# Projection stage of a hybrid attention and retention layer: new order of the first four blocks, one inverse root for queries and keys of a block, later transposes, other order of transfers

## The diff under test

The first four blocks go through q, then k, then v, with norm and transpose of blocks 2 and 3 between the q steps, of block 4 ahead of the k steps and of block 5 ahead of the v steps. A new step `roots` holds ln, exp and the scaling; in blocks 4 to 16 one `roots` serves q and k of a block, on 16 columns. `qktr` is split into `qtr` and `ktr`, both through PSUM bank 6; bank 7 joins the banks of the projections. In blocks 4 to 16 the norm runs three blocks ahead. Four more buffers for x lie in the space of two later weights. The loads of the k and v weights wait for x of block 2, loads of x of blocks 4 to 7 wait for the first half of the k weight, and the tables and the state are loaded behind x of block 16.

```diff
@@ -152,34 +152,69 @@
     def bank(self, kind):
         n = self.nbank[kind]
         self.nbank[kind] += 1
-        return 2 + n % 4 if kind == "p" else 6 + n % 2
+        return (2, 3, 4, 5, 7)[n % 5] if kind == "p" else 6 + n % 2
 
     def projections(self):
+
+
+        def project(b, what):
+            self.add("proj", b, what, self.bank("p"))
+            if what != "v":
+                self.add("roots", b, what, self.proj_bank(b, "q"), self.proj_bank(b, "k"))
+
+        def rows(b, ahead):
+            if b + ahead <= 16:
+                self.add("norm", b + ahead)
+
+        def turned(b):
+            if b <= 16:
+                self.add("xtr", b, b % 2)
+
+        for b in range(2):
+            self.add("norm", b)
+        for b in range(2):
+            turned(b)
+        project(0, "q")
+        project(1, "q")
+        for b in (2, 3):
+            self.add("norm", b)
+            turned(b)
+            project(b, "q")
+            self.add("qtr", b - 2)
+        self.add("norm", 4)
+        turned(4)
         for b in range(4):
-            self.add("norm", b)
-        for b in range(3):
-            self.add("xtr", b, b % 2)
-        for b in range(3):
+            project(b, "k")
+            if b < 2:
+                self.add("qtr", b + 2)
+            if b:
+                self.add("ktr", b - 1)
+        self.add("norm", 5)
+        turned(5)
+        for b in range(4):
+            project(b, "v")
+            if b == 1:
+                self.add("ktr", 3)
+        self.add("norm", 6)
+        for b in range(4, 17):
             self.add("proj", b, "q", self.bank("p"))
-        self.add("xtr", 3, 1)
-        for b in range(3):
             self.add("proj", b, "k", self.bank("p"))
-        self.add("norm", 4)
-        self.add("xtr", 4, 0)
-        for b in range(3):
-            self.add("proj", b, "v", self.bank("p"))
-            self.add("qktr", b)
-        for b in range(3, 17):
-            if b + 2 <= 16:
-                self.add("norm", b + 2)
-            self.add("proj", b, "q", self.bank("p"))
-            if b > 3:
-                self.add("qktr", b - 1)
-            self.add("proj", b, "k", self.bank("p"))
-            if b + 2 <= 16:
-                self.add("xtr", b + 2, b % 2)
-            self.add("proj", b, "v", self.bank("p"))
-        self.add("qktr", 16)
+            if b > 4:
+                self.add("qtr", b - 1)
+            rows(b, 3)
+            self.add("roots", b, "qk", self.proj_bank(b, "q"), self.proj_bank(b, "k"))
+            turned(b + 2)
+            if b > 4:
+                self.add("ktr", b - 1)
+            project(b, "v")
+        self.add("qtr", 16)
+        self.add("ktr", 16)
+
+    def proj_bank(self, b, what):
+
+        for s in self.steps:
+            if s[0:3] == ("proj", b, what):
+                return s[3]
...
+    xin += [WB[:, 8192 + 2048 * i:10240 + 2048 * i].bitcast(F32) for i in range(4)]
...
+    ss8 = ar.take(32, F32).rearrange("p (n g) -> p n g", n=2)
+    rs8 = ar.take(32, F32).rearrange("p (n g) -> p n g", n=2)
+
+    def x_slot(b):
+
+        return xin[b if b < 8 else b % 4]
...
-        def qktr(b):
+        def qtr(b):
             nt = blk_info(b)[1]
             take(6, "qT", b)
             e.wait_ge(*at("qn", b))
@@ -652,10 +692,13 @@
                 ins = e.transpose(out=banks_bf[6][:, h * 128:h * 128 + nt], in_=qnb[b % 3][0:nt, h * 128:(h + 1) * 128],
                                   identity=ident[0:nt, 0:nt])
             ins.then_inc(up("qk_tr", "q_tr", b), 1)
-            take(7, "kT", b)
+
+        def ktr(b):
+            nt = blk_info(b)[1]
+            take(6, "kT", b)
             e.wait_ge(*at("knb", b))
             for h in range(4):
-                ins = e.transpose(out=banks_bf[7][:, h * 128:h * 128 + nt], in_=knb[b % 3][0:nt, h * 128:(h + 1) * 128],
+                ins = e.transpose(out=banks_bf[6][:, h * 128:h * 128 + nt], in_=knb[b % 3][0:nt, h * 128:(h + 1) * 128],
                                   identity=ident[0:nt, 0:nt])
             ins.then_inc(up("qk_tr", "k_tr", b), 1)
...
-                e.wait_ge(*at("ss8", n - 2))
-            e.activation(out=sq[n % 2][0:nt, :], in_=banks[bk][0:nt, :], func=AF.Square).then_inc(up("sq", "sq", n), 1)
-            e.wait_ge(*at("ss8", n))
-
-            eps, mean = (epscol[0:nt, 1:2], 1.0) if what == "q" else (epscol[0:nt, 0:1], 1.0 / 64)
-            e.activation(out=rs8[0:nt, n % 4, :], in_=ss8[0:nt, n % 4, :], func=AF.Ln, bias=eps, scale=mean
-                         ).then_inc(up("rs8", "rs8_ln", n), 1)
-            e.wait_ge(*at("rs8_ln", n))
-            e.activation(out=rs8[0:nt, n % 4, :], in_=rs8[0:nt, n % 4, :], func=AF.Exp, scale=-0.5
-                         ).then_inc(up("rs8", "rs8", n), 1)
-
-        def qktr(b):
+                e.wait_ge(*at("ss8", *sq_order[n - 2]))
+            e.activation(out=sq[n % 2][0:nt, :], in_=banks[bk][0:nt, :], func=AF.Square).then_inc(up("sq", "sq", b, what), 1)
+
+        def roots(b, what, bq, bkk):
+            nt = blk_info(b)[1]
+            own = root_cols[what]
+            e.wait_ge(*at("ss8", b, what[-1]))
+            e.activation(out=rs8[0:nt, b % 2, own], in_=ss8[0:nt, b % 2, own], func=AF.Ln, bias=epscol[0:nt, 0:1],
+                         scale=1.0 / 64).then_inc(up("rs8", "rs8_ln", b, what), 1)
+            e.wait_ge(*at("rs8_ln", b, what))
+            e.activation(out=rs8[0:nt, b % 2, own], in_=rs8[0:nt, b % 2, own], func=AF.Exp, scale=-0.5
+                         ).then_inc(up("rs8", "rs8", b, what), 1)
+
...
             n = state["sq"]
             state["sq"] += 1
-            e.wait_ge(*at("sq", n))
-            e.tensor_reduce(out=ss8[0:nt, n % 4, :], in_=sq[n % 2][0:nt, :].rearrange("p (g d) -> p g d", g=8), axis=AX.X,
-                            op=ALU.add).then_inc(up("ss8", "ss8", n), 1)
-            e.wait_ge(*at("rs8", n))
-            scale = rs8[0:nt, n % 4, :].unsqueeze(2).to_broadcast([nt, 8, 64])
-            src = banks[bk][0:nt, :].rearrange("p (g d) -> p g d", g=8)
-            if what == "q":
-                if b >= 3:
-                    e.wait_ge(*at("q_tr", b - 3))
-                e.tensor_tensor(out=qnb[b % 3][0:nt, :].rearrange("p (g d) -> p g d", g=8), in0=src, in1=scale, op=ALU.mult
-                                ).then_inc(up("qn", "qn", b), 1)
-            else:
-                if b:
-                    e.wait_ge(*at("kob", b - 1))
-                e.tensor_tensor(out=knf[0:nt, :].rearrange("p (g d) -> p g d", g=8), in0=src, in1=scale, op=ALU.mult
-                                ).then_inc(up("knf", "knf", b), 1)
-
-        def qktr(b):
+            e.wait_ge(*at("sq", b, what))
+            e.tensor_reduce(out=ss8[0:nt, b % 2, root_cols[what]], in_=sq[n % 2][0:nt, :].rearrange("p (g d) -> p g d", g=8),
+                            axis=AX.X, op=ALU.add).then_inc(up("ss8", "ss8", b, what), 1)
+
+        def roots(b, what, bq, bkk):
+            nt = blk_info(b)[1]
+            e.wait_ge(*at("rs8", b, what))
+            for one in what:
+                scale = rs8[0:nt, b % 2, root_cols[one]].unsqueeze(2).to_broadcast([nt, 8, 64])
+                src = banks[bq if one == "q" else bkk][0:nt, :].rearrange("p (g d) -> p g d", g=8)
+                if one == "q":
+                    if b >= 3:
+                        e.wait_ge(*at("q_tr", b - 3))
+                    e.tensor_tensor(out=qnb[b % 3][0:nt, :].rearrange("p (g d) -> p g d", g=8), in0=src, in1=scale,
+                                    op=ALU.mult).then_inc(up("qn", "qn", b), 1)
+                else:
+                    if b:
+                        e.wait_ge(*at("kob", b - 1))
+                    e.tensor_tensor(out=knf[0:nt, :].rearrange("p (g d) -> p g d", g=8), in0=src, in1=scale, op=ALU.mult
+                                    ).then_inc(up("knf", "knf", b), 1)
+
...
+                e.tensor_scalar(out=qkg[:, 0:1], in0=qkg[:, 0:1], scalar1=0.125, scalar2=None, op0=ALU.mult
+                                ).then_inc(up("setup", "q_gain"), 1)
+                e.wait_ge(*at("q_gain"))
...
         for i, (what, Wt) in enumerate((("q", Wq), ("k", Wk), ("v", Wv))):
+            if what == "k":
+                e.wait_ge(*at("xin", 2))
...
+                    if what == "rv":
+                        e.wait_ge(*at("xnb", 7))
...
+        def roots(b, what, bq, bkk):
+            if what != "q":
+                keys_out(b, blk_info(b)[1])
...
-            e.dma_start(out=xin[b % 4][0:nt, :], in_=rows(x_p, x_s, b)).then_inc(up("xin%d" % (b % 4), "xin", b, by=16), 16)
+            slot = b if b < 8 else b % 4
+            e.dma_start(out=x_slot(b)[0:nt, :], in_=rows(x_p, x_s, b)).then_inc(up("xin%d" % slot, "xin", b, by=16), 16)
...
-        tables = [(Dtab[:].rearrange("p h c -> p (h c)"), c_D), (zeta, c_zeta), (epsx, c_epsx)]
-        for i, (dst, src) in enumerate(tables):
-            key = ("tables",) if i == len(tables) - 1 else ("table", i)
```

(70 more changed lines are left out.)

## The program it belongs to

```python
def rmsnorm(x, g=None):
    xf = x.astype(jnp.float32)
    y = xf * lax.rsqrt(jnp.mean(xf * xf, axis=-1, keepdims=True) + EPS)
    if g is not None:
        y = y * g.astype(jnp.float32)
    return y.astype(x.dtype)
...
def layer_inputs(x, norm_g, w_in, b_gate, qn_g, kn_g):
    B, T = x.shape[0], x.shape[1]
    h = rmsnorm(x, norm_g) @ w_in
    qa, ka, va, za, qb, kb, vb, zb, ga, gb = jnp.split(h, _split_points(), axis=-1)
    qa = rmsnorm(qa.reshape(B, T, H_A, 2, DK_A), qn_g)
    ka = rmsnorm(ka.reshape(B, T, H_A, 2, DK_A), kn_g)
    va = va.reshape(B, T, H_A, DV_A)
...
```

## Baseline

| | |
|---|---|
| time, median of 3 runs | 874.54 us (872.03 to 920.47) |
| the profiled execution's own time | 872.65 us |
| its span, slowest core | 870.9 us |
| PE, DVE, ACT, POOL busy over the span | 83%, 41%, 45%, 31% |
| mean granted TensorE clock of the cores | 0.960 to 0.968 |
| first matmul of a projection starts at | 26.76 us |
| first matmul that is not of the projection stage (L622, `za`) starts at | 166.06 us |
| PE, DVE, ACT busy from 100 to 120 us | 16.96, 13.12, 11.37 us |
| DMA engines busy, 0 to 10, 10 to 20, 20 to 30, 30 to 40, 40 to 50 us | 0.70, 1.01, 1.02, 0.87, 0.20 |
| granted clock from 40 to 50 us; from 50 to 60 us | 0.67; 0.98 |

### Its profile

One profiled execution on the slowest core, in us unless ns is written; L12 is line 12 of the kernel. 1 busy time (PEld: TensorE's weight loads), 2 busy tenths in 40 slices (PEclk: granted clock), 3 DMA queues, 4 the chain that ended last, 5 costly groups with the idle time before them and its releaser, 6 DMA issues.

```text
span 870.9 us, 17380 instructions; the slowest of 8 cores (865.2 to 870.9 us)
## 1 busy us (share of the span) xinstructions
PE 724.2 (83%) x5366; PEld 400.5 (46%) x5366; DVE 353.0 (41%) x984; ACT 394.0 (45%) x762; POOL 273.8 (31%) x779
## 2 busy tenths in 40 slices
PE   0678888889888787898887868878799999999996
PEld 0234444345454444555454435444344444566643
DVE  2446666314344343544454354344422223322232
ACT  2345565466565556566465645644332220233300
POOL 1125444504262523425161134322622220122200
PEclk9989999999999999899799998989999999999999
DMA  8836886364040404404040030000593007400047
GB/s 185 208 105 139 215 184 147 96 75 59 5 50 1 50 3 49 49 2 50 1 50 1 2 56 1 2 1 1 117 166 70 0 1 242 134 1 2 1 121 254
DMA packets 42121, 63.03 MB, mean 72 GB/s; under 512 B 20144, under 2 KB 26416, under 8 KB 40624
## 3 DMA queue, kind: packets, MB, share of 16 engines
q0 software_dynamic: 24432, 25.33, 21.2%
q1 hardware_dynamic: 17600, 36.60, 13.1%
HBM read 69.29 MB, written 17.83 MB: 100 GB/s over the span
## 4 chain that ended last, share of the span: by engine, by line
PE 46%; issue 15%; DVE 11%; POOL 11%; ACT 9%; DMA 5%; POOLq 1%; DVEq 1%; SPq 0%; ACTq 0%
PE psall L622 10%; PE psall L867 7%; PE psall L852 6%; PE psall L846 6%; PE psall L878 4%; PE psall L717 4%; DMA KVQ<-x_p 3%; DVE OAB L1106 2%; PE psall L676 2%; DMA OAB<-x_p 2%; POOL smalls L1451 2%; POOL smalls L1445 2%; POOL smalls L1443 2%; POOL smalls L1447 2%; ACT TMP L909 2%
## 5 line engine op out<-in xcount | busy, mean ns | idle before, releaser
L965 ACT ACTIVATE TMP<-psall,btab 128x768 bf16<-128x768 f32 (+2 forms) x204 | 163.9, 829 | 93.8 <-PE psall L676 53.8
L622 PE MATMUL psall<-WB,XNT 128*128 128x512 bf16 (+1 forms) x408 | 103.8, 400 | 13.0 <-DVE TMP L1183 7.2
L717 PE MATMUL psall<-KVQ,TMP 128*128 128x129 bf16 x1088 | 98.4, 225 | 17.7 <-ACT TMP L965 16.6
L643 PE MATMUL psall<-WA,XNT 128*128 128x512 bf16 (+1 forms) x408 | 97.3, 391 | 0.0
L1341 DVE SCALAR_TENSOR_TENSOR TMP<-TMP,psall 128x512 f32<-128x512 f32 (+2 forms) x80 | 47.2, 594 | 118.5 <-PE psall L867 67.8
L717 PEld LDWEIGHTS psall<-KVQ,TMP 128*128 128x128 bf16 x1088 | 71.3, 99 | 47.3 <-issue 38.5
L1535 POOL TENSOR_TENSOR KVQ<-TMP 128x512 bf16<-128x512 f32 (+2 forms) x40 | 43.1, 1078 | 153.1 <-DVE TMP L1341 153.1
L1035 ACT ACTIVATE TMP<-psall,smalls 128x512 f32<-128x512 f32 (+2 forms) x40 | 24.5, 614 | 112.6 <-PE psall L846 112.6
L676 PE MATMUL psall<-KVQ 64*128 64x384 bf16 (+2 forms) x408 | 67.0, 325 | 0.0
L622 PEld LDWEIGHTS psall<-WB,XNT 128*128 128x128 bf16 (+1 forms) x408 | 38.5, 102 | 58.3 <-issue 24.8
L878 PE MATMUL psall<-WA,KVQ 128*128 128x512 bf16 (+1 forms) x272 | 60.8, 386 | 2.5 <-POOL KVQ L1535 2.5
(11 more groups left out here) (150 smaller groups left out, 1173.9 us busy)
## 6 DMA issues: line engine op xcount, KB each, us to landing
OAB<-x_p SPq DMA_DIRECT2D x16, 512.0 KB, 8.2
KVQ<-x_p SPq DMA_DIRECT2D x16, 512.0 KB, 5.3
WB<-w_in POOLq DMA_DIRECT2D x7, 1024.0 KB, 13.6
y_p<-KVQ SPq DMA_DIRECT2D x24, 256.0 KB, 3.4
k_p<-TMP SPq DMA_DIRECT2D x16, 256.0 KB, 2.6
v_p<-TMP SPq DMA_DIRECT2D x16, 256.0 KB, 3.2
WA<-ck POOLq DMA_DIRECT2D x8, 512.0 KB, 7.9
WA<-cv POOLq DMA_DIRECT2D x32, 128.0 KB, 7.7
```

The lines of the kernel that those rows point to most:

```text
L622: ins = e.matmul(banks[bk][0:nt, :], lhsT=XNT[:, kc_, c0:c0 + nt], rhs=Wt[:, kc_, :], start=(kc_ == 0), stop=(kc_ == 7))
L643: ins = e.matmul(banks[bk][0:nt, :], lhsT=XNT[:, c, c0:c0 + nt], rhs=Wt[:, c, :], start=(c == 0), stop=(c == 7))
L717: ins = e.matmul(banks[4 + c][:, qi * 129:(qi + 1) * 129], lhsT=p[:, c * 384 + qi * 128:c * 384 + (qi + 1) * 128], rhs=V[:, j - 1, h, 0:12 ...
L965: ins = e.activation(out=p[:, 0:768].rearrange("p (c n) -> p c n", c=2)[:, :, c0:nq], in_=two[:, :, c0:nq], func=AF.Exp, bias=btab[:, col: ...
```

## Expected

It took the kernel, where the change acts, to be bound by ping-pong between in-order engines, not by one engine or, after the start, transfers. Sum: 874.5 + 10 (start) - 2 (block 4) = 882.5, likeliest 882 us, range 866 to 893.

## Measured

The edit cost 2.9% of the run time.

The changed kernel takes 907.11 us (median of 4 runs, 898.52 to 943.32) against 874.71 us of the kernel before. Two of these four runs (913.34 and 943.32) were slowed by a lower granted clock on some cores, as single runs of most kernels here are, so every ratio and every later time of a kernel is taken from the other runs alone. Of these the changed kernel has 898.1, 898.52 and 900.88 us, and the ratio to the kernel before is 1.029, 95% interval 1.025 to 1.033: it is about 25 us slower. The profiled execution took 900.88 us (872.65 before).

A forecast was written before the change was run, and what follows sets the result against it.

The forecast's parts named there:

- a chain at the start: Blocks 0 to 3: ScalarE takes norms 2 to 4 only after earlier q roots; keys start some 29 us after the first projection.
- a wait at a shared PSUM bank in the later blocks: Blocks 4 to 16: ktr shares bank 6 with qtr; TensorE waits for square, sum and copy, 2.2 us in a block's sum.
- the cost of the start: Before block 4: it starts near 73 us instead of 62.5, 10 us lost.
- a turn: Start, projection to projection: projection 1.8, square to exp 2.2, norm 2.0, scaling 1.3 to 1.5, transposes and copy 1.5: about 9 us.
- the key steps: Start, after the q steps: bank 6 shared in turn, a 2.2 us root each, then norm 5: add 21 us.
- the values: Start, v projections after the key steps and norm 5: add 8 us.
- The first projection: Start: begins at 13 to 17 us instead of 26.8, with the k and v weights held back.
- Blocks 4 to 16: Projection stage: 3.6 + 2.2 + 0.2 + 1.8 = 7.8 us a block, as before, despite one ln and exp pair fewer.
- Block 4, which was to save 2 us: First block after the start: the only one without a ktr, so it alone saves 2 us.
- The strongest way to the other side: Block 4 no later, short bank 6 wait, blocks at 6.7 us: 13 back, 861 us; faster by over 2% 0.07.
- the end move one for one with the stage: Projection stage to kernel end: its gain or loss moves the end equally, since the middle behind is mostly TensorE.

## Review

### Why the prediction was wrong

The forecast was 882 us, 866 to 893, and the kernel takes about 899 (1.029 of the time before). The direction was right, and so were the two mechanisms that decide it, a chain at the start and a wait at a shared PSUM bank in the later blocks; the cost of the start was put at less than half of what it is.

- **Main cause: in the first four blocks each norm stands behind the root of the block before, in the in-order queue of ScalarE.** Projection, square, sum, root (ln and exp), norm, scaling, transposes and copy become one chain from one projection to the next, and TensorE idles 4.8 to 5.7 us ahead of the transposes of each of blocks 2 to 5. With only these four norms, of blocks 2 to 5, moved one projection earlier the kernel took 880.3 us, and with the whole old order of the start 879.0 us, where the changed kernel takes about 899. The prediction had this mechanism. That ScalarE and VectorE take their work strictly in order is also what the Trainium skill says ("TensorE: Matmul & The Clock Gate", Architectural detail: the array is 16× 32×32, not 1× 128×128). The traces agree: ScalarE stood idle for 7.21 us ahead of the square of q2 (the queries of block 2) at 33.62 us, and began the norm of block 3 only at 35.61, right after the root's exp at 35.49; moved ahead in the list, the same norm began at 26.39 us with no wait for data.
- **What failed: the size of the terms of the start.** The prediction put a turn, from one projection to the next, at 9 us, with a projection of 1.8 us as seen at full clock. Measured were 11.5 us (29.90 to 41.38) and 10.4 (41.38 to 51.74), since 8 matmuls took 3.57 us and a group of transposes 1.01 instead of 0.61; with matmuls that nothing reads in the idle stretches and the clock at 1.00 the first of these turns took 9.4 us, close to the forecast. Keys started 35.7 us after the first projection instead of 29, the key steps with norm 5 took 23.5 us instead of 21, the values 9.4 instead of 8. Block 4 started at 84.6 us instead of the forecast 73: a loss of 22 us where 10 were put down.
- **Why the terms were too small: the stage that the chain left mostly idle also lost its clock, and the sum had no term for it.** The granted clock was 0.50 from 30 to 40 us and 0.66 to 0.83 from 40 to 80. Up to the first key projection an estimate from the rows gives about 5.6 us that the half clock added: 1.0 for half of q0 (1.92 us for 4 matmuls), 0.4 for each of three groups of transposes (1.01 for 0.61), 1.7 each for q2 and q3 (3.57 for 1.89). A wait of 1.51 us for the second half of the q weight comes on top, for which the sum had no term either. The kernel before had shown the lower clock: 0.67 from 40 to 50 us, around an idle wait of 7.89 us. With 80 matmuls that nothing reads put into the four idle stretches the clock stayed at 1.00 from 20 to 40 us and the kernel took 892.5 us, 6 less. So the clock is shown as a part of the miss; how large a part it is in the key and value steps, where 3.9 us were missed and only one of the waits was filled, stays open. The Trainium skill says that matmuls should execute back to back in batches, because the engine scales its power with utilization ("Perfetto Trace Analysis", Matmul Optimizations). The traces agree in this stage: the granted clock was 0.50 from 30 to 40 us with the gaps and 1.00 with them filled.
- **The first projection, forecast at 13 to 17 us, began at 16.00, but not for the reason given.** The prediction put it down to the k and v weights that are held back. With all transfers put back it still began at 13.8 to 16.8 us on the eight cores, and with the old order of steps and the new transfers at 25.48 on the slowest. The hit was luck: what brings it is that the transposes of block 2 no longer stand ahead of it. The 10.8 us won there were soon spent: by 51.7 us the kernel before had done seven projections, the changed one four.
- **Blocks 4 to 16 came out nearly as forecast.** 7.8 us a block were forecast, 7.75 measured, 7.81 before. The prediction said that the transposes of the keys, sharing a bank with those of the queries, would wait for square, sum and copy of the block, and this was the 1.51 us wait in each block. With the keys' transposes in a bank of their own, and the projections on four banks again, the block fell to 6.55 us and the kernel to 879.5 us. So the rest of the change is worth 1.2 us a block, and the shared bank took it back whole. That this is the gain of the single root is not shown: the vanished wait for GpSimd's cast alone was 1.23 us a block, and no run separates the root from the later place of the keys' transposes. Block 4, which was to save 2 us, took 6.4 us, 8.2 before, but over the whole stretch from block 4 to the middle stage nothing of it was left: 104.2 us, 103.4 before (means of the cores). The Trainium skill asks for independent matmul groups to rotate through different PSUM banks ("Perfetto Trace Analysis", Matmuls). This run bears it out, by 7.75 and 6.55 us.
- **The transfers made no difference.** With only them put back the ratio to the kernel before was 1.028, as with the change whole.
- **The strongest way to the other side was the right one to name, but two edits away**: block 4 no later than before and no wait at the bank. With the old order of the start and the keys' own bank both put back the kernel took 860.1 us, ratio 0.985, where the prediction had written 861.
- **What stays open:** about 5 us of the 28 between the two profiled executions lie behind the projection stage, where the prediction had the end move one for one with the stage. In the first 154 us of the middle stage the granted clock was 0.94 after and 0.99 before, on the slowest cores. No run separates what sets that, and the kernels with the start or the bank put back show 0.97 and 0.94 over the same stretch.

### What to carry to other kernels

In a kernel with in-order engines, where a step is put in the list is a cost of its own: before a step goes behind another, ask whether its inputs are there already, and let work whose data has arrived (the next norm) go ahead of work that waits for another engine (this block's root). When a buffer is given up to merge or widen something, follow who empties it and what stands ahead of that in its engine's order; here 1.2 us a block was won and paid back as a 1.5 us wait at a PSUM bank. When a profile shows a lower granted clock around gaps, as the kernel before did, price the same work in a new chain with gaps at that clock too: here the loss came out at less than half without it and the other small terms.

### What the runs showed of the hardware

Adding 80 matmuls of 512 columns to idle stretches of about 5 us made the kernel 6 us faster (ratios 1.022 and 1.029 to the kernel before): in the changed kernel TensorE was granted half its clock from 30 to 40 us after an idle stretch of 5.65 us, and with the stretches filled 1.00. A store of 256 KB of v, with a load of 1 MB under way, landed 14.83 us after its issue (the median over the kernel is 5.3 us) and held ScalarE's copy for 3.6 us in the changed kernel, where a block takes 7.75 us. With the keys' transposes in a bank of their own a block took 6.55 us, and a store of v that took 15.43 us held the copy for 6.0 us: the copy waits for the store two blocks back, and two blocks were 13.1 us.
